# Where the high halves of layer 1's weights come from: ScalarE's casts or converting DMAs

## The chip, the cores and the metric

The kernel runs on one core of a Trainium2 chip. Times are microseconds (us) of device time for one execution. The core's engines run their own instruction streams side by side and wait for each other on semaphores: TensorE (PE, matrix products), VectorE (DVE, elementwise), ScalarE (ACT, elementwise and activation functions), GpSimd (POOL) and SyncE (SP), the last of which only issues DMAs here. POOL issues DMAs too, from a queue of its own.

## The reference

Two layers over a sequence of 256 tokens with 1024 channels, in float32. The change concerns the second, an attention layer with 16 heads of 64 channels. With 256 tokens there is one block of keys, so the block selection is empty and what is left is causal attention:

```
h = rms_norm(x, norm1_g)
q, k, v, z = split(h @ w_in1, 4)                 # w_in1: 1024 x 4096
q = rms_norm(q per head) * 64**-0.5 ; k = rms_norm(k per head)
p = softmax(q k^T - slope * distance, causal)    # per head
x = x + ((p v) * silu(z)) @ w_out1               # w_out1: 1024 x 1024
```

The first layer (pooling, a convolution, gates and two projections) runs before it and is not touched.

## The kernel before

All weights are cut into 49 units of 128 x 2048 float32 values, 1 MB each. SP brings unit n from HBM into `raw`, which has four buffers. A product in full float32 would be slow on TensorE, so for most units the weights and the activations are split in two: a high half (`w_hi`, rounded to the type fp32r) and what is left (`w_lo`, raw minus high), and three fp32r products are summed, `L997`, `L998` and `L999`. `w_hi` and `w_lo` have four buffers each.

Per unit this takes two casts on ScalarE (`cut_hi`, L409, each half a unit) and two subtractions on VectorE (`cut_lo`, L669). Unit n's `raw` buffer is loaded again, with unit n + 4, when both its subtractions are done. Its `w_hi` buffer is free when the products that read it are done (`unit_done`, `slot_free`).

Layer 1 takes these units in this order. Units 29 to 32 are its gate (Z1). Units 33 to 44 are six pairs, here called K0, Q0, V0 (keys, queries and values of heads 0 to 7) and K1, Q1, V1 (heads 8 to 15). Units 45 to 48 are the output projection (O1). A pair is 16 steps on PE (`token_step`), of three products of 128 x 512 each. A unit of O1 is 16 times three products of 128 x 256.

The attention of heads 0 to 7 is woven into K1, Q1 and V1 and that of heads 8 to 15 into the end of V1 and into O1. Every engine goes through the same step numbers (`attention_step`) in its own program order. For each head these follow each other: the scores on PE (L1215), the bias and the maximum on DVE (L907, `head_bias`), the exponential on ACT (L571), the division by the sum on DVE (L913 and L916, `head_scale`), a transpose on PE into the one bank TR (L1225, `head_turn`), the copy out of TR on ACT (L579, `head_turn_out`), the product with the values on PE (L1239), the gate on DVE (L926), a cast on ACT (L583) and a subtraction on DVE (L930). After each K or Q pair come the sums of squares per head: ACT squares one half of the tokens (L616), DVE sums it (L957, `qk_sums`), then ACT squares the other half, into the same tile, which therefore waits for the first sum. POOL takes the reciprocal root (L394, L396) and DVE scales (L967). The scaled keys and queries are transposed on PE (L1194), also into TR, and copied out by ACT (L626).

Two tables say at which of a pair's 16 steps the next pair's two units are cut: `CUT_HI_AT` = (3, 9) for ACT and `CUT_LO_AT` = (5, 11) for DVE. In O1 units 47 and 48 are cut at two more steps. PE starts a pair when the first halves of both its units have been cut, which makes three of the pair's four subtractions:

```
if k % 4 == 0 and t == 0:
    arrived(n, k // 4)
    arrived(n + 1, k // 4)
```

Of the kernel before, what the change touches and what calls it, by code (L numbers as in the profile page):

```python
# [48 lines left out]
KU = [33, 39]  # L49
# [3 lines left out]
O1 = [45 + i for i in range(4)]  # L53
NU = 49

NATIVE = frozenset((0, 5, 7, 9, 11, 13, 15, 17, 21))
ADDED = (22, 25)
WARM = 20
RAW = 4
CUT = 4  # L60
# [14 lines left out]
def cut_index(n):  # L75

    return sum(1 for m in range(n) if m not in NATIVE)
# [10 lines left out]
def stored_at(n):  # L88

    if not PAIRS[0] <= n < O1[0]:  # L90
        return n
    pair, second = divmod(n - PAIRS[0], 2)
    octet, kind = divmod(pair, 3)
    return PAIRS[0] + 3 * (2 * octet + second) + kind


def cut_slot(n):

    return (cut_index(n) - cut_index(Z1[0])) % 3 if n < Z1[0] else (n - Z1[0]) % 4


def released(n):

    return n + 1 if n < PAIRS[0] or n >= O1[0] else PAIRS[(n - PAIRS[0]) // 2] + 2


def slot_free(n):

    if n == Z1[3]:
        return released(OB[3])  # L110
    before = [m for m in CUTS if m < n and cut_slot(m) == cut_slot(n)]
    return released(before[-1]) if before else None
# [6 lines left out]


STEPS = 48
CUT_HI_AT, CUT_LO_AT = (3, 9), (5, 11)
SUM_AT, NORM_AT = (0, 1), (5, 8)
KT_AT, QT_AT = (28, 32), (STEPS - 5, STEPS - 3)

# [95 lines left out]
def hybrid_trunk(nc, xT, w, vec, const, out):  # L221
    with ExitStack() as ctx:
        def sb(name, shape, dt=F32):
            return ctx.enter_context(nc.sbuf_tensor(name, shape, dt))

        def sem(name):
            return ctx.enter_context(nc.semaphore(name))

        raw = sb("raw", [P, RAW, UNIT])
        w_hi = sb("w_hi", [P, CUT, UNIT], F32R)  # L230
# [70 lines left out]
        raw_in = [sem(f"raw_in{i}") for i in range(RAW)]  # L301
        ones_set, pads_set, qs_set = sem("ones_set"), sem("pads_set"), sem("qs_set")
        hi_cut, lo_cut = sem("hi_cut"), sem("lo_cut")
        minus_hi = sem("minus_hi")
        lo_added = [sem(f"lo_added{i}") for i in range(2)]
        unit_done = sem("unit_done")
        sq_ready, folded = sem("sq_ready"), sem("folded")
# [26 lines left out]
        def column(c, n=1):  # L334
            return V_[:, c:c + n]
# [5 lines left out]
        @block.sync  # L341
        def _(sp):
            for i in range(2):
                sp.dma_start(X[:, 4 * i:4 * i + 4, :], xT[:, 4 * i:4 * i + 4, :]).then_inc(x_in[i], 16)
            for n in range(NU):
                m = n - RAW
                if m >= 0:
                    if m in NATIVE:
                        sp.wait_ge(unit_done, m + 1)
                    elif m in ADDED:  # L350
                        for half in range(2):
                            sp.wait_ge(lo_added[half], 16 * ADDED.index(m) + 16)
                    else:
                        sp.wait_ge(lo_cut, 2 * low_cuts(m) + 2)
                sp.dma_start(raw[:, n % RAW, :], w[stored_at(n), :, :]).then_inc(raw_in[n % RAW], 16)
                if n == 3:
                    sp.dma_start(C_[:, :], const).then_inc(const_in, 16)
            for m in range(4):
                sp.wait_ge(x_updated, 4 + m + 1)
                sp.dma_start(out[:, 2 * m:2 * m + 2, :], X[:, 2 * m:2 * m + 2, :]).then_inc(stored, 16)  # L360
            sp.wait_ge(stored, 64)


        @block.gpsimd
        def _(pool):
            nc.gpsimd.memset(ones[:, :], 1.0 / D).then_inc(ones_set, 1)
            nc.gpsimd.memset(eps[:, :], EPS).then_inc(ones_set, 1)
            nc.gpsimd.memset(mhalf[:, :], -0.5).then_inc(pads_set, 1)
            nc.gpsimd.memset(U[:, :, 0:PAD], 0.0).then_inc(pads_set, 1)
            nc.gpsimd.memset(AP[:, :, 0:APAD], 0.0).then_inc(pads_set, 1)  # L370
            pool.wait_ge(vec_in, 16)
            pool.wait_ge(const_in, 16)
            nc.gpsimd.tensor_tensor(qscale[:, :], C_[:, QSC:QSC + KD], column(GQ).to_broadcast([P, KD]),
                                    ALU.mult).then_inc(qs_set, 1)
            pool.wait_ge(pads_set, 3)

            for n in range(BG[1], OA[0]):
                for pair, item in side_items(n):
                    if item > 1:
                        pool.wait_ge(side_ready[pair], item + 1)  # L380
                        if item > 3:
                            pool.wait_ge(side_added[pair][item % 2], 16 * (item // 2 - 1))
                        pool.dma_start(side_v[:, pair, item % 2, :, :], side_ring[:, pair, item % 2, :, :],  # L383
                                       accum_op=ALU.add).then_inc(side_added[pair][item % 2], 16)

            for i, n in enumerate(ADDED):
                for half in range(2):
                    pool.wait_ge(minus_hi, 2 * i + half + 1)
                    pool.dma_start(halves(w_lo, cut_slot(n), half).bitcast(F32), halves(raw, n % RAW, half),
                                   accum_op=ALU.add).then_inc(lo_added[half], 16)  # L390

            for r in range(8):
                pool.wait_ge(qk_ss, r + 1)
                nc.gpsimd.tensor_scalar(sr[:, r % 2, :], ss[:, r % 2, :], EPS, None, ALU.add).then_inc(qk_sr, 1)  # L394
                pool.wait_ge(qk_sr, r + 1)
                nc.gpsimd.tensor_tensor(si[:, r % 2, :], sr[:, r % 2, :], mhalf[:, :], ALU.pow).then_inc(qk_si, 1)  # L396


        @block.scalar
        def _(act):  # L400
            def cut_hi(n):

                if n >= NU or n in NATIVE:
                    return
                act.wait_ge(raw_in[n % RAW], 16 * (n // RAW + 1))
                if slot_free(n):
                    act.wait_ge(unit_done, slot_free(n))
                for half in range(2):
                    nc.scalar.copy(halves(w_hi, cut_slot(n), half), halves(raw, n % RAW, half)).then_inc(hi_cut, 1)  # L409
                    if n in ADDED:  # L410
                        act.wait_ge(hi_cut, 2 * cut_index(n) + half + 1)
                        nc.scalar.mul(halves(w_lo, cut_slot(n), half), halves(w_hi, cut_slot(n), half).bitcast(F32),
                                      -1.0).then_inc(minus_hi, 1)
# [56 lines left out]
            for n in range(1, OA[0] + 1):  # L470
# [6 lines left out]
                if n - 1 in ZA:  # L477
                    i = n - 1 - ZA[0]
# [16 lines left out]
                if n in BG:  # L495
                    i = n // 2
# [21 lines left out]
                if n in ZB or n in ZA:  # L518
                    i = n - ZB[0] if n in ZB else n - ZA[0]
# [116 lines left out]
            for octet in range(2):  # L636
                for u, n in enumerate((KU[octet], QU[octet], VU[octet])):
                    for i in range(16):
                        s = 16 * u + i
                        for half in range(2):  # L640
                            if s == KT_AT[half]:
                                qk_turn_out(octet, 0, half)
                            if s == QT_AT[half]:
                                qk_turn_out(octet, 1, half)
                        attention_step(s + STEPS * (octet - 1))
                        if i in CUT_HI_AT:
                            cut_hi(n + 2 + CUT_HI_AT.index(i))
                    if u < 2:
                        qk_squares(n, octet, u)
                    else:  # L650
                        value_out(octet)
            for s in range(STEPS, STEPS + 40):
                attention_step(s)
                if s == STEPS + 2:
                    cut_hi(O1[2])
                if s == STEPS + 6:
                    cut_hi(O1[3])


        @block.vector  # L660
        def _(dve):
            def cut_lo(n, parts=(0, 1)):

                if n >= NU or n in NATIVE or n in ADDED:
                    return
                s = cut_index(n)
                for half in parts:
                    dve.wait_ge(hi_cut, 2 * s + half + 1)
                    nc.vector.tensor_tensor(halves(w_lo, cut_slot(n), half), halves(raw, n % RAW, half),  # L669
                                            halves(w_hi, cut_slot(n), half).bitcast(F32), ALU.subtract).then_inc(lo_cut, 1)  # L670

# [128 lines left out]
            for n in range(1, OA[0] + 1):  # L800
                if n < OA[0]:
                    cut_lo(n + 2)
                m = n - 1
                if m in BV:
                    i = m // 2
# [15 lines left out]
                if m in ZA:  # L821
                    i = m - ZA[0]
# [158 lines left out]
                                cut_lo(n + 2 + half)  # L981
            for s in range(STEPS, STEPS + 40):
                attention_step(s)
                if s == STEPS + 2:
                    cut_lo(O1[2])
                if s == STEPS + 6:
                    cut_lo(O1[3])
            for m in range(4):
                residual(m, 1)
# [377 lines left out]
```

## Time and profile before

| | |
|---|---|
| median of 3 runs | 341.54 us (341.4 to 341.61) |
| the profiled execution, device time | 341.72 us |
| its span, first to last instruction | 339.9 us |
| PE busy | 330.2 us, 97% of the span |
| DVE / ACT / POOL busy | 266.1 / 226.1 / 37.6 us |
| casts of weights on ACT (L409), whole kernel | 80 of 1045 ns, 79.3 us |
| subtractions on DVE (L669), whole kernel | 76 of 1219 ns, 89.2 us |
| read from HBM | 52.88 MB, 159 GB/s over the span |

The profiled execution lies 1.8 us above its span and 0.2 us above the median of the runs. Busy time on PE is modelled at the ends of matmuls, so whether PE stands still is read from the idle time ahead of an instruction, not from the 97%.

### The profile page before, as it was taken

The page shows a single profiled execution, that of the slowest core. Times are in us where ns is not written, and L with a number is a line of the kernel's source. Part 1 is how long each engine was busy: PE and PEld are TensorE (multiplying, and loading weights), DVE is VectorE, ACT ScalarE, POOL GpSimd, SP SyncE. Part 2 cuts the span into 40 slices and gives each one's busy share as a digit, 9 for nine tenths or more (in the row PEclk, how much of TensorE's full clock was granted, in tenths as well). Part 3 has the DMA queues.
Part 4 walks back from the last instruction along what each step waited for, and adds up shares of the span by engine and source line. Part 5 has one row for each costly group of instructions (what it writes and reads, how often), then busy time and mean ns, then how long its engine had stood idle before and what let it go on. Part 6 is the DMA issues. An engine that isn't in the chain of part 4 may idle for free.

```text
span 339.9 us, 5724 instructions
## 1 busy us (share of the span) xinstructions
PE 330.2 (97%) x2196; PEld 297.9 (88%) x2196; DVE 266.1 (78%) x493; ACT 226.1 (67%) x425; POOL 37.6 (11%) x50
## 2 busy tenths in 40 slices
PE   8999999999999999999989999999999999998995
PEld 8899999998989999989989999988887666787885
DVE  3998988999989999989787799648535776767433
ACT  5756776959799995149885457835757576675430
POOL 0000011223242201001100000004400211200000
PEclk9999999999999999999999999999999999999999
DMA  7987047898999858945959334691463333000003
GB/s 279 393 337 282 1 126 185 264 241 210 289 211 252 271 152 302 222 158 216 214 170 366 120 125 131 253 360 53 196 247 116 133 124 123 2 1 2 0 3 123
DMA packets 11691, 61.63 MB, mean 181 GB/s; under 512 B 1296, under 2 KB 1424, under 8 KB 5392
## 3 DMA queue, kind: packets, MB, share of 16 engines
q1 hardware_dynamic: 8064, 53.78, 43.8%
q0 software_dynamic: 3456, 7.34, 12.3%
q8 instruction: 17, 0.28, 0.3%
q10 hardware_dynamic: 144, 0.15, 0.2%
q14 instruction: 10, 0.08, 0.1%
HBM read 52.88 MB, written 1.05 MB: 159 GB/s over the span
## 4 chain that ended last, share of the span: by engine, by line
PE 55%; DVE 24%; ACT 11%; DMA 6%; issue 3%; SPq 0%; ACTq 0%; DVEq 0%
PE bank L997 14%; PE bank L999 14%; PE bank L998 14%; DVE w_lo L669 8%; DVE scratch L782 4%; PE bank L1031 4%; DVE scratch L787 4%; DMA w_lo<-raw 3%; DMA raw<-w 3%; ACT w_hi L409 3%; PE bank L1057 2%; PE bank L1215 2%; ACT scratch L492 2%; PE bank L1225 2%; ACT side_ring L467 1%
## 5 line engine op out<-in xcount | busy, mean ns | idle before, releaser
L669 DVE TENSOR_TENSOR w_lo<-raw,w_hi 128x1024 fp32r<-128x1024 f32 x76 | 89.2, 1219 | 10.6 <-ACT w_hi L409 10.3
L409 ACT CAST w_hi<-raw 128x1024 fp32r<-128x1024 f32 x80 | 79.3, 1045 | 5.6 <-PE bank L999 3.0
L997 PE MATMUL bank<-h_hi,w_hi 128*128 128x256 f32 x208 | 59.6, 287 | 0.6 <-DVE w_lo L669 0.6
L998 PE MATMUL bank<-h_lo,w_hi 128*128 128x256 f32 x208 | 58.9, 283 | 0.0
L999 PE MATMUL bank<-h_hi,w_lo 128*128 128x256 f32 x208 | 58.8, 283 | 0.0
L1031 PE MATMUL bank<-H,raw 128*128 128x256 f32 x256 | 56.8, 379 | 0.8 <-DMA raw<-w 0.8
L1031 PEld LDWEIGHTS bank<-H,raw 128*128 128x128 f32 x256 | 48.0, 190 | 7.2 <-DMA raw<-w 1.0
L782 DVE SCALAR_TENSOR_TENSOR scratch<-scratch,params 128x256 f32<-128x256 f32 x114 | 47.0, 477 | 4.4 <-ACT scratch L505 4.3
L997 PE MATMUL bank<-ya_hi,w_hi 128*128 128x256 f32 x160 | 47.3, 295 | 0.0
L998 PE MATMUL bank<-ya_lo,w_hi 128*128 128x256 f32 x160 | 45.2, 283 | 0.0
L999 PE MATMUL bank<-ya_hi,w_lo 128*128 128x256 f32 x160 | 45.2, 283 | 0.0
L997 PEld LDWEIGHTS bank<-h_hi,w_hi 128*128 128x128 f32 x208 | 39.9, 192 | 1.7 <-issue 1.6
L998 PEld LDWEIGHTS bank<-h_lo,w_hi 128*128 128x128 f32 x208 | 39.9, 192 | 0.1
L999 PEld LDWEIGHTS bank<-h_hi,w_lo 128*128 128x128 f32 x208 | 39.9, 192 | 0.0
L997 PE MATMUL bank<-w_hi,h_hi 128*128 128x512 f32 x96 | 39.6, 412 | 0.0
L999 PE MATMUL bank<-w_hi,h_lo 128*128 128x512 f32 x96 | 37.6, 392 | 0.0
L998 PE MATMUL bank<-w_lo,h_hi 128*128 128x512 f32 x96 | 37.5, 391 | 0.0
L492 ACT ACTIVATE scratch<-scratch,params 128x256 f32<-128x256 f32 x78 | 32.2, 498 | 0.7 <-DVE scratch L787 0.7
L997 PEld LDWEIGHTS bank<-ya_hi,w_hi 128*128 128x128 f32 x160 | 30.6, 191 | 1.9 <-issue 1.7
L998 PEld LDWEIGHTS bank<-ya_lo,w_hi 128*128 128x128 f32 x160 | 30.6, 191 | 0.2
L999 PEld LDWEIGHTS bank<-ya_hi,w_lo 128*128 128x128 f32 x160 | 30.6, 191 | 0.0
L383 POOL DMA_DIRECT2D side_v<-side_ring x20 | 17.6, 906 | 83.0 <-ACT side_ring L467 78.7
(101 smaller groups left out, 544.9 us busy)
## 6 DMA issues: line engine op xcount, KB each, us to landing
raw<-w SPq DMA_DIRECT2D x49, 1024.0 KB, 5.0
side_v<-side_ring POOLq DMA_DIRECT2D x20, 256.0 KB, 5.9
w_lo<-raw POOLq DMA_DIRECT2D x4, 512.0 KB, 7.7
X<-xT SPq DMA_DIRECT2D x2, 512.0 KB, 5.1
out<-X SPq DMA_DIRECT2D x4, 256.0 KB, 2.7
consts<-const SPq DMA_DIRECT2D x1, 290.0 KB, 13.4
params<-vec ACTq DMA_DIRECT2D x1, 149.0 KB, 4.8
```

What stands on the lines that cost most here:

```text
L383: pool.dma_start(side_v[:, pair, item % 2, :, :], side_ring[:, pair, item % 2, :, :], accum_op=ALU.add).then_inc(side_added[pair][item % 2 ...
L409: nc.scalar.copy(halves(w_hi, cut_slot(n), half), halves(raw, n % RAW, half)).then_inc(hi_cut, 1)
L492: last = nc.scalar.mul(PR[:, 2 * (product % PRODUCTS) + i, :], U[:, c, k:k + S], column(CW + TAPS * c + k))
L669: nc.vector.tensor_tensor(halves(w_lo, cut_slot(n), half), halves(raw, n % RAW, half), halves(w_hi, cut_slot(n), half).bitcast(F32), ALU.s ...
L782: nc.vector.scalar_tensor_tensor(V[:, c, :], U[:, c, k:k + S], column(CW + TAPS * c + k), V[:, c, :], ALU.mult, ALU.add).then_inc(tap, 1)
L787: nc.vector.tensor_tensor(V[:, c:c + 2, :], V[:, c:c + 2, :], PR[:, b:b + 2, :], ALU.add).then_inc(tap, 1)
L997: nc.tensor.matmul(dst, wh, ah, start=start, stop=False, skip_group_check=True)
L998: nc.tensor.matmul(dst, wh, al, start=False, stop=False, skip_group_check=True)
L999: return nc.tensor.matmul(dst, wl, ah, start=False, stop=stop, skip_group_check=True)
L1031: last = nc.tensor.matmul(dst, wr, H[:, k, :], start=start, stop=stop, skip_group_check=True)
L1057: return nc.tensor.matmul(dst, wr, SZ[:, (KD if n in OB else 0) + tile, :], start=start and m % 2 == 0, stop=stop, skip_group_check=True)
L1215: done = nc.tensor.matmul(SC[odd][:, P * t:P * t + keys], qT[r:r + DH, j, c, P * t:P * t + P], kT[r:r + DH, j, c, 0:keys], start=t == 0, s ...
```

## The change

For units 33 to 48 ScalarE casts nothing any more. Instead POOL issues one DMA per unit from the weights in HBM straight into the unit's `w_hi` buffer, and since the two types differ the DMA converts. Each waits until the buffer is free, and signals a semaphore of the buffer (`hi_in`). VectorE's subtraction waits for that and for the raw weights. SP still brings the raw weights of the same units, so that these units are read from HBM twice. VectorE's cuts move to the steps 11 and 14 of a pair, and in O1 to the steps 58 and 62 where they were 50 and 54.

```diff
-CUT_HI_AT, CUT_LO_AT = (3, 9), (5, 11)
+CUT_LO_AT = (11, 14)
...
+            def cast_in(n):
+
+                pool.wait_ge(unit_done, slot_free(n))
+                pool.dma_start(w_hi[:, cut_slot(n), :], w[stored_at(n), :, :]).then_inc(hi_in[cut_slot(n)], 16)
+
+            for n in range(KU[0], KU[0] + 4):
+                cast_in(n)
             for r in range(8):
+                if r % 2 == 0:
+                    for n in (range(37, 39), range(39, 41), range(41, 45), range(45, 47))[r // 2]:
+                        cast_in(n)
                 pool.wait_ge(qk_ss, r + 1)
...
+            for n in O1[2:]:
+                cast_in(n)
...
-                if n >= NU or n in NATIVE:
+                if n >= KU[0] or n in NATIVE:
                     return
...
-                        if i in CUT_HI_AT:
-                            cut_hi(n + 2 + CUT_HI_AT.index(i))
...
-                if s == STEPS + 2:
-                    cut_hi(O1[2])
-                if s == STEPS + 6:
-                    cut_hi(O1[3])
...
-                    dve.wait_ge(hi_cut, 2 * s + half + 1)
+                    if n >= KU[0]:
+                        dve.wait_ge(raw_in[n % RAW], 16 * (n // RAW + 1))
+                        dve.wait_ge(hi_in[cut_slot(n)], 16 * ((n - KU[0]) // CUT + 1))
+                    else:
+                        dve.wait_ge(hi_cut, 2 * s + half + 1)
...
-                if s == STEPS + 2:
+                if s == STEPS + 10:
                     cut_lo(O1[2])
-                if s == STEPS + 6:
+                if s == STEPS + 14:
                     cut_lo(O1[3])
```

The order of VectorE's instructions in the pair K1, from the cut at step 11 to the sum of squares after the pair, before (`w_lo<-raw,w_hi` is a cut, two halves in one row; L913 and L916 are the division for a head; L926 is the gate of a pair of heads; L957 is the sum of squares; in the second gap stands the division for the odd head):

```order
L669 TENSOR_TENSOR w_lo<-raw,w_hi 128x1024 x2
...
L913 RECIPROCAL scratch<-scratch 128x2
L916 TENSOR_SCALAR scratch<-scratch 128x128
L916 TENSOR_SCALAR scratch<-scratch 128x256
L926 TENSOR_TENSOR scratch<-bank,scratch 128x256
...
L957 TENSOR_REDUCE scratch<-scratch 128x8
```

The same place of VectorE's order now (L680 is the cut, L924 and L927 the division, L937 the gate, L968 the sum of squares):

```order
L680 TENSOR_TENSOR w_lo<-raw,w_hi 128x1024 x2
...
L924 RECIPROCAL scratch<-scratch 128x2
L927 TENSOR_SCALAR scratch<-scratch 128x128
L927 TENSOR_SCALAR scratch<-scratch 128x256
L680 TENSOR_TENSOR w_lo<-raw,w_hi 128x1024 x2
L937 TENSOR_TENSOR scratch<-bank,scratch 128x256
...
L968 TENSOR_REDUCE scratch<-scratch 128x8
```

The cut that stood at step 5, between the pair's first two heads, now stands between the divisions of the even and the odd head at step 14, ahead of the gate and of the sum of squares. Q1 reads the same.

POOL's order from the last accumulating DMA of layer 0 to its second pair of roots, before:

```order
L389 DMA w_lo<-raw 128x1024 x4
L394 TENSOR_SCALAR scratch<-scratch 128x8
L396 TENSOR_TENSOR scratch<-scratch,mhalf 128x8
L394 TENSOR_SCALAR scratch<-scratch 128x8
L396 TENSOR_TENSOR scratch<-scratch,mhalf 128x8
L394 TENSOR_SCALAR scratch<-scratch 128x8
```

The same place of POOL's order now (`w_hi<-w` is a converting DMA of one unit):

```order
L390 DMA w_lo<-raw 128x1024 x4
L396 DMA w_hi<-w 128x2048 x6
L405 TENSOR_SCALAR scratch<-scratch 128x8
L407 TENSOR_TENSOR scratch<-scratch,mhalf 128x8
L405 TENSOR_SCALAR scratch<-scratch 128x8
L407 TENSOR_TENSOR scratch<-scratch,mhalf 128x8
L396 DMA w_hi<-w 128x2048 x2
L405 TENSOR_SCALAR scratch<-scratch 128x8
```

Six DMAs (units 33 to 38) stand ahead of the first root and two (39 and 40) ahead of the third, so that a root waits behind their issue.

## Rows read from the trace of the kernel before

**Rows 1.** Busy time by stretch, one pair each (K0, Q0, V0, K1); columns in the heading.

```profile
core 0: us, PE busy (x) PEld busy (x) DVE busy (x) ACT busy (x) POOL busy (x), PEclk, DMA share, GB/s
218.36:229.26 10.90, 10.90 (x50) 9.01 (x49) 5.22 (x5) 4.86 (x6) 0.00 (x0) 1.00 0.94 377
229.26:240.64 11.38, 11.38 (x54) 9.35 (x53) 7.20 (x8) 5.84 (x9) 3.81 (x4) 1.00 0.36 128
240.64:252.95 12.31, 12.31 (x61) 10.23 (x60) 7.20 (x8) 7.38 (x13) 3.80 (x4) 1.00 0.56 205
252.95:267.87 14.92, 14.92 (x79) 10.90 (x78) 9.15 (x31) 10.88 (x26) 0.00 (x0) 1.00 0.28 93
```

**Rows 2.** PE's timeline: start, length, engine, line, operation, [idle before <-releaser].

```profile
269.26 0.49 PE L1225 MATMUL bank<-consts,scratch 128*128 128x128 f32 x3
...
270.61 0.52 PE L1225 MATMUL bank<-consts,scratch 128*128 128x128 f32 x3 [0.16 <-ACT scratch L579]
...
277.89 0.49 PE L1225 MATMUL bank<-consts,scratch 128*128 128x128 f32 x3
...
279.93 0.52 PE L1225 MATMUL bank<-consts,scratch 128*128 128x128 f32 x3 [0.85 <-ACT scratch L579]
...
288.64 0.52 PE L1225 MATMUL bank<-consts,scratch 128*128 128x128 f32 x3 [0.40 <-ACT scratch L626]
...
313.22 0.28 PE L999 MATMUL bank<-ya_hi,w_lo 128*128 128x256 f32 x1
314.39 0.52 PE L1225 MATMUL bank<-consts,scratch 128*128 128x128 f32 x3 [0.90 <-ACT scratch L579]
```

**Rows 3.** VectorE's timeline at the end of K1, columns as in rows 2.

```profile
263.95 2.36 DVE L669 TENSOR_TENSOR w_lo<-raw,w_hi 128x1024 fp32r<-128x1024 f32 x2
266.22 0.28 DVE L907 CUSTOM_DVE_ANT_0 scratch<-consts,bank 128x128 f32<-128x128 f32 x1
...
267.43 0.42 DVE L926 TENSOR_TENSOR scratch<-bank,scratch 128x256 f32<-128x256 f32 x1
...
268.43 0.68 DVE L957 TENSOR_REDUCE scratch<-scratch 128x8 f32<-128x512 f32 x1
```

**Rows 4.** ScalarE's timeline at the start of Q1.

```profile
269.20 0.60 ACT L616 ACTIVATE scratch<-bank 128x512 f32<-128x512 f32 x1 [1.18 <-DVE scratch L957]
...
269.99 0.48 ACT L579 COPY scratch<-bank 128x384 f32<-128x384 f32 x1
```

**Rows 5.** VectorE's timeline at the end of Q1.

```profile
281.89 2.36 DVE L669 TENSOR_TENSOR w_lo<-raw,w_hi 128x1024 fp32r<-128x1024 f32 x2
...
286.38 0.69 DVE L957 TENSOR_REDUCE scratch<-scratch 128x8 f32<-128x512 f32 x1
```

**Rows 6.** ScalarE's timeline in Q1, V1 and O1.

```profile
277.42 1.99 ACT L409 CAST w_hi<-raw 128x1024 fp32r<-128x1024 f32 x2
279.31 0.47 ACT L579 COPY scratch<-bank 128x384 f32<-128x384 f32 x1
...
287.66 0.83 ACT L626 ACTIVATE scratch<-bank,params 128x256 f32<-128x256 f32 x2
```

**Rows 7.** VectorE's timeline in O1.

```profile
310.08 2.36 DVE L669 TENSOR_TENSOR w_lo<-raw,w_hi 128x1024 fp32r<-128x1024 f32 x2 [1.07 <-ACT w_hi L409]
```

**Rows 8.** The page's DMA queues: packets, MB, share of 16 engines' span.

```profile
q1 hardware_dynamic: 8064, 53.78, 43.8%
q0 software_dynamic: 3456, 7.34, 12.3%
```

**Rows 9.** Tile `raw`: SP's loads of 1 MB: issue in ns, then landing.

```profile
L355 SPq DMA_DIRECT2D raw<-w x14: 327/328/328, 203.6 to 284.3; - x14
...
DMA to landing us min/median/max: 4.7/4.8/5.4
```

**Rows 10.** Tile `w_lo`: POOL's issues of the accumulating DMAs, ns min/median/max.

```profile
L389 POOL DMA_DIRECT2D w_lo<-raw x4: 859/859/859, 133.7 to 162.6; - x4
```

**Rows 11.** POOL's timeline in Q0.

```profile
230.19 0.24 POOL L394 TENSOR_SCALAR scratch<-scratch 128x8 f32<-128x8 f32 x1 [66.78 <-DVE scratch L957]
```

More of the change, by code:

```diff
@@ L304, in hybrid_trunk @@
         minus_hi = sem("minus_hi")
+        hi_in = [sem(f"hi_in{i}") for i in range(CUT)]
         lo_added = [sem(f"lo_added{i}") for i in range(2)]
```

## Prediction

> **What bounds the kernel now.** I read the stretches first: in K0, Q0 and V0 PE is busy all the time, at full clock, one product behind the other [rows 1]. Then I looked for PE standing still from K0 to the end. There are four places, all of them transposes that wait for ACT to empty the bank TR: 0.16, 0.85, 0.40 and 0.90 us, 2.3 us in all [rows 2]. So TensorE bounds layer 1, and a ScalarE without its casts can give back no more than about 2.3 us. The chain of waits shows much more time on VectorE and ScalarE from K1 on, but most of that ran beside PE, and only the four waits are lost.
>
> Where each wait comes from matters more than its size. The one at 270.61 begins on VectorE: the sum of squares starts at 268.43, ACT's second square needs it (269.20), then come ACT's cast for the heads and the copy out of TR (269.99), and PE goes on at 270.61 [rows 2 to 4]. From the sum to PE's transpose that is 2.18 us, all of it dependent work. The wait at 288.64 is the same chain one pair later, through ACT's copy L626: 2.26 us from the sum at 286.38 [rows 2, 5, 6]. No cast stands in these two. In the other two a cast does: at 277.42 a cast of 1.99 us holds ACT until the copy at 279.31 [rows 6], and in O1 VectorE's cut at 310.08 waited 1.07 us for ACT's cast, and held up the division behind it [rows 7].
>
> **Taken away.** 32 casts on ACT, which nobody but these two waits feels. The wait at 279.93 goes: 277.89 to 279.93 is 2.04 us between two transposes, while 269.26 to 270.61 is 1.35, of which 0.16 is idle, so 1.19 without a stall. That gives 0.85 us back. At 314.39 the last product before the stall starts at 313.22 and the next thing should start one product (0.12 us) later, at 313.34: 1.05 us back. There VectorE's cut also leaves the spot, for step 62, so nothing comes in its place. Sum: -1.90 us.
>
> **Moved: VectorE's cuts.** This is the term that decides. A pair's two cuts now stand at steps 11 and 14. Nothing changes in K1 up to VectorE's cut at 263.95, since step 11 had a cut before too. Bias and division follow as before, until 267.43. There the gate stood, then the other division, and at 268.43 the sum [rows 3]. Now the second cut starts at 267.43. One cut moves what is behind it by 2.27 us (263.95 to 266.22, the next start). Two things are queued behind it or wait for it:
> - PE's first step of Q1 needs the first half of this cut, at 267.43 + 1.2 = 268.6, where PE is ready at 267.87 [rows 1]. That costs 0.8 us, but it is swallowed by the next.
> - The sum starts at 268.43 + 2.27 = 270.70, and 2.18 us later, at 272.88, PE gets its transpose instead of at 270.61. PE had waited there already, so it has no slack: the whole 2.27 us arrive at PE.
>
> The next pair repeats it. Until the second cut of Q1 everything follows PE's shift (2.27 - 0.85 = 1.42), then the cut comes between the first division and the gate, where it did not stand before (one cut from 281.89 to the sum at 286.38, two now) [rows 5]. PE was idle at 288.64, so again 2.27 us arrive in full. Should PE have had slack in a place that the rows do not show, this term would be smaller, at the least 0; above 2.27 each it cannot get, being one cut. I take both in full: +4.54 us.
>
> In V1 the cuts come at steps 43 and 46, where VectorE has little to do until O1, and in O1 they come ahead of divisions whose transposes are more than a step away: 0.
>
> **Added: 16 converting DMAs on POOL's queue.** Their cost on PE is the lateness of the first half-cut of a pair's second unit. A pair's two casts cannot be issued before the pair two ahead has been computed, since they share buffers, so each must fit into one pair. In Q0: the buffers come free at 229.26, POOL issues each in 0.86 us [rows 10], and at 230.1 bytes begin to move. What a converted MB costs no row shows. Plain loads cost 339.9 x 0.438 / 53.78 = 2.77 us per MB of all 16 engines; the accumulating DMAs cost 339.9 x 0.123 / 7.34 = 5.70 [rows 8]. These are my bounds. I take 2.77: an accumulating DMA must read what it adds to as well, and takes about twice the time; a converting one reads one stream. Besides the two casts up to one raw unit is moving, which the cut just before let go: 3 MB, 8.3 us, to 238.4. A plain load lands 4.7 us after its issue begins, 1.6 us more than its 2.77 of moving and its 0.33 of issue [rows 9], so the second cast lands by 240.0, and its first half is cut by 241.2. V0 begins at 240.64. If half of the raw unit has moved by then it is 239.8. So between 0 and 0.6 us. In V0 the same sum from 240.64 gives 252.6 against 252.95: 0. K1 has 14.9 us of products to cover it [rows 1]: 0. K0 is the crowded place: the 16 engines were 0.94 busy there already, and unit 36 can be cast only from 218.36 on. I estimate that besides its own MB some 1.4 MB of raw units and of unit 35's cast are still to be moved at 219.2: 2.4 MB, 6.6 us, with another raw unit beginning meanwhile some 1 us more, so landed by 228.4 and half cut by 229.6 against 229.26. Between 0 and 0.5 us. I take 0.4 us in all, out of 0 to 1.1.
>
> Two more things happen on POOL. It issues two casts ahead of its roots, so the root at 230.19 slips to about 231.1 and the second by as much [rows 11]; VectorE scales 0.9 us later, and the transposes that need it come seven steps later: 0. And SP's queue gets its raw buffers by the cuts, hence later by the moved steps, but a raw unit is needed a whole pair later: 0.
>
> **Sum.** -1.90 + 4.54 + 0.4 = +3.04 us. On the profiled execution's 341.72 that is 344.8; the median lies 0.18 lower, so 344.6 us, 0.9% slower than now. The ends around it: with 0 for the DMAs and one of the two moved cuts only half felt (1.1 less) 343.1; with 1.1 for the DMAs and a further 1.2 us (one half-cut in O1) 346.5.
>
> **Rivals.**
> - *Converting costs more per MB than loading.* The middle of the two bounds is 4.2 us per MB: 2.77 + 8.4 = 11.2 us of moving in Q0, landing at 230.1 + 11.2 + 1.6 = 242.9, cut by 244.1, 3.5 us late; in V0 3.0 us late; in K0 some 1.5. About 344.2 + 8 = 352. For it: 5.70 on the same queue. Against: one stream instead of two. A rule of the Trainium skill speaks for this rival: the page DMA: Bandwidth & Descriptors, section Bandwidth, gives 6.15 us for a 1 MB load issued from GpSimd, and two of those in a row would land at about 242.4 in Q0, which by it makes Q0 about 3 us late and the time about 350. The 1 MB loads of this trace land in 4.8 us [rows 9], but they are SP's, and no run here shows such a load from GpSimd yet.
> - *It costs as much as accumulating.* 14.2 us of moving per pair: 6.5 us late in Q0, 6 in V0, some 4 in K0, and some 2 in K1 in spite of its length. About 344.2 + 18 = 362. For it: that queue's only rate in this trace.
> - *Not slower: the second cut is covered.* If the chain behind VectorE's second cut did not reach PE, because ACT, free of its casts, runs ahead of it, only the -1.90 would be left: 341.54 - 1.9 + 0.4 = 340.0. It decides in favour as soon as the second cut ends before the pair's last scores are divided, that is if VectorE were 2.3 us ahead at step 14. Against it: VectorE went from 263.95 to 268.43 without a gap [rows 3], and ACT's second square waits for VectorE whatever ACT has to do.
> - *Nothing to be seen.* Parts of both, with one of the two chains felt: 341.5 - 1.9 + 2.3 = 341.9.
>
> **How the numbers follow.** The forecast's case, 342.4 to 347: 0.63. The first rival, 347 to 354: 0.15. The second: 0.10. Not slower by the third: 0.07; the fourth: 0.05. A measurement of this kernel can tell about 0.2% (0.7 us) from no change, so faster 0.07, same 0.05, slower 0.88. A range from 341.7 to 354 holds the forecast's case, the first rival and most of the fourth, some 0.8.
>
> **What would show it.** Right: in the changed profile no cast of weights on ACT after the gate; the transposes at the start of Q1 and of V1 have idle time of 2 us and more ahead of them, where it was 0.16 and 0.40, released by ACT's copies, with VectorE's second cut just ahead of the sum; the waits of 0.85 and 0.90 are gone; converting DMAs land 5 to 9 us after their issue. Wrong: cuts in Q0 and V0 that end at the pair's boundary with PE waiting for them, landings over 10 us, or POOL's issue much longer than 0.86 us (a finer cut of the bytes); on the other side, if the sums after K1 and Q1 start no later, counted from PE's last scores, than before.

## The result and the profile after

The changed kernel takes **347.05 us** (median of 4 runs, 346.67 to 347.11) against 341.58 (341.4 to 341.74) for the kernel before on the same chip: ratio 1.0158, interval 1.014 to 1.0175. That is 5.5 us slower; 344.6 was forecast. The profiled execution took 347.11 us with a span of 345.3, so the two traces lie 5.4 us apart. Lines of the changed kernel stand 11 to 13 higher than in the rows of before.

The page first: engines, the DMA queues, and the DMA issues (KB each, then us from issue to landing).

```profile
PE 332.1 (96%) x2196; PEld 298.9 (87%) x2196; DVE 266.1 (77%) x493; ACT 196.3 (57%) x393; POOL 46.5 (13%) x66
...
q1 hardware_dynamic: 8064, 53.78, 42.2%
q0 software_dynamic: 5760, 24.12, 24.9%
...
L422 ACT CAST w_hi<-raw 128x1024 fp32r<-128x1024 f32 x48 | 47.7, 1043 | 5.7 <-PE bank L1010 3.0
...
raw<-w SPq DMA_DIRECT2D x49, 1024.0 KB, 6.5
w_hi<-w POOLq DMA_DIRECT2D x16, 1024.0 KB, 7.1
```

ACT lost 30 us of busy time, near the 31.6 us of its row of casts (79.3 before, 47.7 now); VectorE did the same work as before. The POOL queue shows what converting costs: 24.9% of 345.3 us is 86.0, less the 12.3% of 339.9 (41.8) that it had before [rows 8], leaves 44.2 us of all 16 engines for 16.78 MB, 2.63 us per MB. SP's plain loads take 0.422 x 345.3 / 53.78 = 2.71. So a converted MB occupies the engines no longer than a plain one.

Now the question of [rows 2]: PE's rows with idle time ahead of them, from K0 to the end. There are five, where there were four.

```profile
241.65 0.47 PE L1008 MATMUL bank<-w_hi,h_hi 128*128 128x512 f32 x1 [0.37 <-DVE w_lo L680]
...
254.42 0.47 PE L1008 MATMUL bank<-w_hi,h_hi 128*128 128x512 f32 x1 [0.65 <-DVE w_lo L680]
...
270.37 0.47 PE L1008 MATMUL bank<-w_hi,h_hi 128*128 128x512 f32 x1 [0.77 <-DVE w_lo L680]
...
274.45 0.52 PE L1236 MATMUL bank<-consts,scratch 128*128 128x128 f32 x3 [1.43 <-ACT scratch L592]
...
293.81 0.87 PE L1236 MATMUL bank<-consts,scratch 128*128 128x128 f32 x3 [2.51 <-ACT scratch L639]
```

Three are products that wait for a cut of VectorE at a pair's start; two are the transposes of [rows 2] at the starts of Q1 and V1, now with 1.43 and 2.51 us where 0.16 and 0.40 stood. The waits of 0.85 and 0.90 are gone. To see what each is worth, the same instructions of PE are compared by their start in both traces:

| instruction of PE | before | after | later by | new since the row above |
|---|---|---|---|---|
| transpose of q and k in Q0 | 237.43 | 237.47 | 0.04 | |
| the same in V0 | 248.61 | 249.25 | 0.64 | +0.60: cast of Q0 late |
| first scores in K1 | 255.08 | 256.65 | 1.57 | +0.93: cast of V0 late |
| transpose at the start of Q1 | 270.61 | 274.45 | 3.84 | +2.27: K1's second cut |
| next scores in Q1 | 280.37 | 283.32 | 2.95 | -0.89: wait of 0.85 gone |
| transpose at the start of V1 | 288.64 | 293.81 | 5.17 | +2.22: Q1's second cut |
| values in V1 | 292.35 | 298.72 | 6.37 | +1.20: see below |
| transpose in O1 | 314.39 | 319.75 | 5.36 | -1.01: wait of 0.90 gone |

**VectorE's second cuts** are where the prediction put them. Its timeline at the ends of K1 and of Q1:

```profile
265.51 2.36 DVE L680 TENSOR_TENSOR w_lo<-raw,w_hi 128x1024 fp32r<-128x1024 f32 x2
...
269.00 2.35 DVE L680 TENSOR_TENSOR w_lo<-raw,w_hi 128x1024 fp32r<-128x1024 f32 x2
271.27 0.42 DVE L937 TENSOR_TENSOR scratch<-bank,scratch 128x256 f32<-128x256 f32 x1
...
272.26 0.68 DVE L968 TENSOR_REDUCE scratch<-scratch 128x8 f32<-128x512 f32 x1
...
288.31 2.35 DVE L680 TENSOR_TENSOR w_lo<-raw,w_hi 128x1024 fp32r<-128x1024 f32 x2
290.58 0.42 DVE L937 TENSOR_TENSOR scratch<-bank,scratch 128x256 f32<-128x256 f32 x1
...
291.57 0.68 DVE L968 TENSOR_REDUCE scratch<-scratch 128x8 f32<-128x512 f32 x1
```

From the first cut of K1 to the sum it was 4.48 us [rows 3]; it is 6.75, and 2.19 us after the sum PE goes on, by the same steps of ACT as before.

**The row nobody forecast** is the 1.20 us behind the long wait. Stretches of V1 (length, busy time of PE, PEld (its weight loads), DVE, ACT, POOL with instructions, then PE's granted clock, the DMA engines' share, GB/s):

```profile
291.00:293.50 2.50, 0.31 (x2) 0.00 (x0) 1.21 (x4) 1.16 (x3) 1.07 (x2) 0.97 1.00 380
293.50:294.50 1.00, 0.69 (x4) 0.72 (x5) 0.51 (x2) 0.46 (x2) 0.83 (x1) 0.50 1.07 418
294.50:295.50 1.00, 1.00 (x4) 0.81 (x4) 1.00 (x2) 0.48 (x1) 0.31 (x2) 0.50 1.01 410
295.50:296.50 1.00, 1.00 (x6) 0.80 (x5) 0.11 (x1) 0.00 (x0) 1.00 (x1) 0.50 1.05 426
296.50:298.00 1.50, 1.50 (x8) 1.23 (x8) 0.00 (x0) 0.48 (x1) 0.59 (x1) 0.92 1.03 415
298.00:300.00 2.00, 2.00 (x14) 1.24 (x13) 0.33 (x1) 0.00 (x0) 0.00 (x0) 1.00 0.61 242
```

PE stood still from about 291.3 to 293.81, and when it went on it had a granted clock of 0.50, the 1.2 GHz level, until 296.5. In that time a product takes 0.63 us (295.34), at full clock 0.39. The Trainium skill (TensorE: Matmul & The Clock Gate, in its part on the HAM clock gate) says that the clock follows how busy PE has been recently; the trace agrees, 0.50 after 2.5 us of standing still.

### The profile page after: what moved, and what is told of

Its sections match the earlier page's. It is cut to its first block, busy times and chain, and to the rows that moved or that the text cites. A ratio compares the mean times of both kernels' runs of the same rounds, so it can differ in the third digit from the quotient of the medians.

```text
span 345.3 us, 5724 instructions
## 1 busy us (share of the span) xinstructions
PE 332.1 (96%) x2196; PEld 298.9 (87%) x2196; DVE 266.1 (77%) x493; ACT 196.3 (57%) x393; POOL 46.5 (13%) x66
## 3 DMA queue, kind: packets, MB, share of 16 engines
q1 hardware_dynamic: 8064, 53.78, 42.2%
q0 software_dynamic: 5760, 24.12, 24.9%
## 4 chain that ended last, share of the span: by engine, by line
PE 55%; DVE 22%; ACT 9%; DMA 9%; issue 3%; SPq 0%; POOL 0%; ACTq 0%; DVEq 0%
PE bank L1008 14%; PE bank L1010 14%; PE bank L1009 14%; DVE w_lo L680 8%; DVE scratch L793 4%; PE bank L1042 4%; DVE scratch L798 4%; DMA w_hi<-w 3%; DMA w_lo<-raw 3%; DMA raw<-w 3%; PE bank L1226 2%; PE bank L1068 2%; ACT w_hi L422 2%; PE bank L1236 2%; ACT scratch L505 2%
## 5 line engine op out<-in xcount | busy, mean ns | idle before, releaser
L680 DVE TENSOR_TENSOR w_lo<-raw,w_hi 128x1024 fp32r<-128x1024 f32 x76 | 89.2, 1219 | 16.9 <-DMA w_hi<-w 13.3
L422 ACT CAST w_hi<-raw 128x1024 fp32r<-128x1024 f32 x48 | 47.7, 1043 | 5.7 <-PE bank L1010 3.0
```

## The experiments

Each was timed beside the kernel before on its chip (medians 341.65 to 341.76). "The changed kernel" is the one of the diff, 347.05 us.

**E1. The changed kernel, VectorE's cuts of K1 and Q1 ahead of the pairs' last divisions.**

```diff
-CUT_LO_AT = (11, 14)
+CUT_LO_AT = (((11, 14), (11, 14), (11, 14)), ((8, 11), (8, 11), (11, 14)))
...
-                            if i == CUT_LO_AT[half]:
+                            if i == CUT_LO_AT[octet][u][half]:
```

> The changed kernel with VectorE's cuts in K1 and Q1 at the steps 8 and 11 instead of 11 and 14, so that only one cut stands between a pair's last scores and its sum of squares; all else, the 16 converting DMAs too, as changed. My theory: the two moved cuts cost 2.27 us each at PE, and the half clock after the long wait before V1 some 1.2 us more; all of that goes, and 347.05 becomes about 341.3, with waits of under 0.5 us ahead of the transposes that start Q1's and V1's chains. Rival, the loss comes from the converting DMAs' traffic: 345 to 347, since the traffic is unchanged.

Measured: 340.96 us (340.55 to 342.7), ratio 0.9986 (0.9973 to 0.9999). PE's waits at the starts of Q1 and V1 are 0.16 and 0.40 again, as before the change:

```profile
242.17 0.47 PE L1008 MATMUL bank<-w_hi,h_hi 128*128 128x512 f32 x1 [0.40 <-DVE w_lo L680]
...
271.77 0.52 PE L1236 MATMUL bank<-consts,scratch 128*128 128x128 f32 x3 [0.16 <-ACT scratch L592]
...
288.90 0.52 PE L1236 MATMUL bank<-consts,scratch 128*128 128x128 f32 x3 [0.40 <-ACT scratch L639]
```

The whole loss of 5.5 us goes with the place of two cuts, and 0.6 us more. Of these 6.1 us the cuts and the half clock are 2.27 + 2.22 + 1.20 = 5.7; in the profiled execution also only one cast was late for PE (0.40 at the start of V0), not two.

**E2. The kernel before with the moved cuts alone.** ScalarE casts everything, no converting DMA.

```diff
-CUT_HI_AT, CUT_LO_AT = (3, 9), (5, 11)
+CUT_HI_AT, CUT_LO_AT = (3, 9), (11, 14)
...
-                if s == STEPS + 2:
+                if s == STEPS + 10:
                     cut_lo(O1[2])
-                if s == STEPS + 6:
+                if s == STEPS + 14:
                     cut_lo(O1[3])
```

> The kernel before with one part of the change alone: VectorE's cuts at the steps 11 and 14 of every pair and 58 and 62 of O1; ScalarE still casts, no converting DMA. My theory: 2 x 2.27 us for the cuts, 1.2 us for the half clock, 1.05 us back in O1 where the cut leaves the division's way, and the wait of 0.85 us behind ScalarE's cast in Q1 stays: 341.58 + 4.7 = 346.3. Rival, the moved cuts cost nothing when the high halves are there in time: 340.5 to 341.6.

Measured: 345.7 us (344.24 to 346.03), ratio 1.0107 (1.0081 to 1.0133). PE's rows with idle time, all there are from K0 on:

```profile
268.72 0.47 PE L997 MATMUL bank<-w_hi,h_hi 128*128 128x512 f32 x1 [0.76 <-DVE w_lo L669]
...
272.80 0.52 PE L1225 MATMUL bank<-consts,scratch 128*128 128x128 f32 x3 [1.43 <-ACT scratch L579]
...
292.17 0.52 PE L1225 MATMUL bank<-consts,scratch 128*128 128x128 f32 x3 [2.51 <-ACT scratch L626]
```

The same waits of 0.76, 1.43 and 2.51 as in the changed kernel; those at the starts of V0 and K1 are missing, so these two belong to the converting DMAs. And the waits of 0.85 and 0.90 are gone **although ScalarE still casts**: the first hint that the casts are not enough to explain them.

**E3. The changed kernel with ScalarE's casts back for units 33 to 40** (K0 to V0 and the pair K1), DMAs from 41 on. VectorE's cuts of the pairs K0 to V0 go back to the steps 5 and 11 with them.

```diff
-CUT_LO_AT = (11, 14)
+CUT_HI_AT = (3, 9)
+CUT_LO_AT = (((5, 11), (5, 11), (5, 11)), ((11, 14), (11, 14), (11, 14)))
...
-                if n >= KU[0] or n in NATIVE:
+                if n >= QU[1] or n in NATIVE:
...
-            for n in range(KU[0], KU[0] + 4):
-                cast_in(n)
...
+                        if octet == 0 and i in CUT_HI_AT:
+                            cut_hi(n + 2 + CUT_HI_AT.index(i))
```

> The changed kernel with the units 33 to 40 cast by ScalarE again at the steps 3 and 9 and cut by VectorE at 5 and 11, so converting DMAs for the units 41 to 48 only; from K1 on as changed. My theory: the lateness of the casts in Q0 and V0 (0.6 and 0.9 us at PE) goes and nothing else, 347.05 - 1.5 = 345.5. Rival, most of the loss is the traffic of the converting DMAs: 342 to 343.5, as half of it goes.

Measured: 345.71 us (344.13 to 345.92), ratio 1.0109 (1.0085 to 1.0132). The waits of 0.37 and 0.65 are gone, the three others stand (0.77, 1.45, 2.52). The converting DMAs' lateness, together with the place of these early cuts, costs 347.05 - 345.71 = 1.3 us, against 1.5 in the table above.

**E4. E3 with the cuts of E1.**

> Both of the other edits together: units 33 to 40 cast by ScalarE as before the change, units 41 to 48 by converting DMAs, VectorE's cuts in K1 and Q1 at the steps 8 and 11. My theory: what is left of the change is its gain, the waits of 0.85 us in Q1 and 1.05 us in O1, so 341.58 - 1.9 = 339.7, faster than both kernels. Rival, converting DMAs beside attention cost something of their own (POOL's roots later, loads later): 341 or more.

Measured: 339.76 us (339.64 to 341.01), ratio 0.9953 (0.9935 to 0.9971): faster than both kernels. Against E1 (340.96) the late DMAs are again worth 1.2 us.

**E5. The changed kernel, only Q1's cuts at 8 and 11.** This asks whether the half clock hangs on the long wait.

```diff
-CUT_LO_AT = (11, 14)
+CUT_LO_AT = (((11, 14), (11, 14), (11, 14)), ((11, 14), (8, 11), (11, 14)))
...
```

> The changed kernel with VectorE's cuts of Q1 alone at steps 8 and 11; K1's stay at 11 and 14. My theory: the second cut of Q1 cost 2.27 us by its place, and PE's standstill of 2.51 us that it caused in V1 was followed by a granted clock of 0.50 that cost 1.2 us more. With the standstill cut to about 0.4 both go: 347.05 - 2.27 - 1.2 = 343.6 us, PE's wait of 1.43 at the start of Q1 stays, and the granted clock in the first 5 us of V1 reads 0.9 or more. Rival: the half clock has nothing to do with the length of the wait ahead of it (it comes at that place in any case): 347.05 - 2.27 = 344.8 us, and 0.50 stands there still.

Measured: 343.02 us (342.95 to 343.36), ratio 1.0041 (1.0026 to 1.0056); 4.0 us off the changed kernel, where the cut alone is 2.27. Laid beside the changed kernel's, its trace is 0.61 us earlier at the first scores in K1 (256.04: one cast less was late), 2.86 at the transpose in V1 (290.95) and 4.06 at the values in V1 (294.66). So 0.61 is the cast, 2.25 the cut, and 1.20 lies between the transpose and the values, where the changed kernel had the half clock. The wait at the start of V1 is 0.40, and the clock stays:

```profile
290.00:291.00 1.00, 0.60 (x4) 0.20 (x3) 0.00 (x0) 1.00 (x4) 0.84 (x3) 1.00 1.00 352
291.00:292.00 1.00, 1.00 (x6) 0.69 (x6) 0.86 (x2) 0.58 (x2) 1.00 (x1) 1.00 0.87 344
292.00:294.00 2.00, 2.00 (x11) 1.64 (x11) 0.85 (x2) 0.48 (x1) 1.83 (x3) 1.00 1.04 414
```

The wait of 1.43 at the start of Q1 is still there (at 273.83), and the profiled execution's mean clock is 1.000: in it no half clock followed that one. With the long wait the drop comes in most executions, not in all: E2's four took 345.69, 345.71 and 346.03 us at mean clocks of 0.994 to 0.995, and 344.24 at 1.000, so the drop is worth about 1.5 us there. All four of the changed kernel had it (0.994 to 0.995). The rival, a half clock that comes at this place in any case, is refuted: E5's four executions kept 0.998 to 1.000. But the long wait is not the only way to a lower clock. One execution of four of E4 (341.01 us) and one of E7 (340.92) also had a mean of 0.994, some 1.2 us above their medians, though the traces of these kernels show PE no wait above 0.41 us from K0 on; where the clock fell in them no trace shows.

**E6. The kernel before with nothing but VectorE's cuts put elsewhere:** K1 and Q1 at 8 and 11, V1 at 11 and 14, O1 at 58 and 62. No converting DMA.

```diff
-CUT_HI_AT, CUT_LO_AT = (3, 9), (5, 11)
+CUT_HI_AT = (3, 9)
+CUT_LO_AT = (((5, 11), (5, 11), (5, 11)), ((8, 11), (8, 11), (11, 14)))
...
-                if s == STEPS + 2:
+                if s == STEPS + 10:
                     cut_lo(O1[2])
-                if s == STEPS + 6:
+                if s == STEPS + 14:
                     cut_lo(O1[3])
```

> The kernel before with ScalarE's casts as they were (no converting DMA at all), and VectorE's cuts alone put elsewhere: K1 and Q1 at 8 and 11, O1 at 58 and 62. Theory A: all that can be won here comes from where VectorE's cuts stand, and ScalarE's casts cost nothing that PE feels: 339.8 us, like the kernel with both, with the waits of 0.85 and 0.90 gone though ScalarE still casts. Theory B, the prediction's reading: these waits are ScalarE's casts; they stay, in Q1 or in O1 or both: 340.7 to 341.6 us.

Measured: 339.84 us (339.58 to 339.94), ratio 0.9943 (0.9927 to 0.996). Theory A. E4 with eight DMAs has 339.76, so with the cuts at these places the casts on ScalarE cost PE nothing that can be measured. In the kernel before, ahead of the cast and the copy of [rows 6], stood VectorE's cut and a head cast that waited for the gate behind it:

```profile
273.73 2.35 DVE L669 TENSOR_TENSOR w_lo<-raw,w_hi 128x1024 fp32r<-128x1024 f32 x2
...
277.10 0.41 ACT L583 CAST ya_hi<-scratch 128x256 fp32r<-128x256 f32 x1 [1.80 <-DVE scratch L926]
```

The same place of ScalarE's timeline in E6:

```profile
275.73 0.41 ACT L584 CAST ya_hi<-scratch 128x256 fp32r<-128x256 f32 x1 [0.28 <-DVE scratch L927]
276.04 2.00 ACT L410 CAST w_hi<-raw 128x1024 fp32r<-128x1024 f32 x2
278.55 0.48 ACT L580 COPY scratch<-bank 128x384 f32<-128x384 f32 x1 [0.52 <-PE bank L1226]
```

The cast of 2 us is there, and the copy behind it now waits 0.52 us for PE, not PE for it. What changed is the row ahead: the cast for the heads waits 0.28 us for VectorE's gate, where it was 1.80. Before, VectorE had its cut at step 5 in front of that gate, and everything on ScalarE came later by it. The cast held PE up only because VectorE had made it late.

**E7. E6, and in K1 and Q1 half of the second cut put off to step 2 of the next pair.**

```diff
-                                cut_lo(n + 2 + half)
+                                cut_lo(n + 2 + half, (0,) if octet and u < 2 and half else (0, 1))
+                        if octet and u and i == 2:
+                            cut_lo(n + 1, (1,))
```

> As the one before (no converting DMA, cuts of K1 and Q1 at 8 and 11), and of the second cut in K1 and in Q1 only the first half stays at step 11; the second half comes at step 2 of the next pair, where the sum of squares is behind it. If the chain sum, ScalarE's square, copy is what PE waits for at the starts of Q1 and V1, VectorE reaches the sums 1.2 us earlier and the waits of 0.16 and 0.41 go: some 0.6 to 0.9 us less than the one before, about 339.1 us. Rival: the second half at step 2 holds up what VectorE does first in the next pair, and PE waits there instead: no gain or up to 1 us more, 339.8 to 340.8.

Measured: 339.75 us (339.4 to 340.92), ratio 0.9949 (0.9931 to 0.9968): no different from E6. The wait of 0.16 went, that of 0.40 stayed:

```profile
285.46 0.69 DVE L958 TENSOR_REDUCE scratch<-scratch 128x8 f32<-128x512 f32 x1 [0.23 <-ACT scratch L617]
```

At the end of Q1 the sum now waits for ScalarE's first square, and that for PE's product: 0.40 us is the chain's own length from the pair's last product, not VectorE's lateness. I had expected 0.6 to 0.9; a miss.

**E8. E7 with converting DMAs for units 41 to 48.**

> As the kernel before this one (cuts of K1 and Q1 at 8 and 11, the second cut split), but the units from 41 on come by converting DMAs, and ScalarE casts only those of layer 1's first octet. If ScalarE's casts in the second octet cost PE nothing, this reads the same as the one before within 0.2%: about 339.1 us. If they cost what the prediction ascribed to them, it is 1 to 1.9 us faster.

Measured: 339.52 us (339.37 to 339.7), ratio 0.9937 (0.9922 to 0.9952). 0.07% below E7, inside the spread. From unit 41 on a converting DMA and a cast cost PE the same: nothing that can be measured.

**E9. E1 with SP held back:** three raw units wait until a pair's casts have landed. **E10** is E1 once more on that chip.

```diff
+LANDED = {39: 36, 40: 38, 42: 40}
...
+                if n in LANDED:
+                    m = LANDED[n]
+                    sp.wait_ge(hi_in[cut_slot(m)], 16 * ((m - KU[0]) // CUT + 1))
                 sp.dma_start(raw[:, n % RAW, :], w[stored_at(n), :, :])
```

> The changed kernel with the cuts of K1 and Q1 at 8 and 11, and SP holds three loads of raw units until a pair's converted ones have landed: unit 39 until 36 is in, 40 until 38, 42 until 40. Theory: the converted halves come late in K0, Q0 and V0 because two raw units move beside them; with the 16 engines to themselves VectorE's second cuts of these pairs end before PE wants them, PE's wait of 0.40 at 242.2 goes and so do its small ones, and the time falls from 341.0 by 0.6 to 1.2 us, towards the 339.8 of the kernels without late units. Rival: they are late by their own bytes and queue (a second DMA of POOL's queue lands late whatever SP does): VectorE still waits for the second one of Q0 until about 240, PE's wait stays, 341.0 or more.

> The kernel beside it without the hold (cuts of K1 and Q1 at 8 and 11), on the same chip for the comparison: 341.0 us.

Measured: E9 344.0 us (342.66 to 344.77), ratio 1.006 (1.0039 to 1.0081); E10 340.61 us (340.17 to 341.25), ratio 0.9966 (0.9954 to 0.9978). VectorE's cuts at the end of Q0 and in K1 in E10, then those of Q0, V0 and K1 in E9:

```profile
240.64 2.36 DVE L680 TENSOR_TENSOR w_lo<-raw,w_hi 128x1024 fp32r<-128x1024 f32 x2 [1.77 <-DMA w_hi<-w]
...
262.29 2.36 DVE L680 TENSOR_TENSOR w_lo<-raw,w_hi 128x1024 fp32r<-128x1024 f32 x2 [2.25 <-DMA w_hi<-w]
```

```profile
235.63 3.55 DVE L684 TENSOR_TENSOR w_lo<-raw,w_hi 128x1024 fp32r<-128x1024 f32 x3
...
249.25 4.81 DVE L684 TENSOR_TENSOR w_lo<-raw,w_hi 128x1024 fp32r<-128x1024 f32 x4 [2.08 <-DMA w_hi<-w]
...
262.85 2.36 DVE L684 TENSOR_TENSOR w_lo<-raw,w_hi 128x1024 fp32r<-128x1024 f32 x2 [3.61 <-DMA w_hi<-w]
266.54 2.36 DVE L684 TENSOR_TENSOR w_lo<-raw,w_hi 128x1024 fp32r<-128x1024 f32 x2 [0.78 <-DMA w_hi<-w]
```

In Q0 the theory holds: with the raw unit held, the second cast lands 7.5 us after its issue instead of 10.0, the cut waits for no DMA any more (in E10 1.77 us), PE has no wait at the starts of V0 and K1, and POOL's issue at the start of K1 comes at 253.48 instead of 254.41. So the second cast of Q0 was late because of what moved beside the two, not by their own bytes alone. In K0 VectorE still waits 3.60 and 4.43 us (3.65 and 4.76 in E10), and in V0 2.08. And the total is the opposite of my expectation: 3.4 us above E10. The held units now move in K1, and there the casts come late:

```profile
254.00:270.00 16.00, 15.64 (x82) 11.12 (x80) 9.01 (x30) 5.78 (x19) 1.67 (x4) 1.00 0.97 380
270.00:290.00 20.00, 18.05 (x95) 12.71 (x96) 14.69 (x46) 8.89 (x29) 3.86 (x5) 0.91 0.61 231
```

The DMA engines are 0.97 busy in K1 (0.86 in E10), VectorE waits 3.61 and 0.78 us for casts and passes it on, PE stands still for 1.79 us ahead of 273.20, and the granted clock falls again (0.91 on average over the 20 us):

```profile
273.20 0.83 PE L1240 MATMUL bank<-consts,scratch 128*128 128x128 f32 x3 [1.79 <-ACT scratch L596]
```

The Trainium skill (DMA: Bandwidth & Descriptors, section "Issuing engines are not separate DMA queues") says that DMAs of the scalar, sync and gpsimd engines run on the same 16 engines and interleave; E9 shows it from both sides.

## Why the prediction was right, and where it was not

The direction and the largest term held; the time was 2.5 us too low. 347.05 lies above both ends of the sum (343.1 and 346.5) and 0.05 us above the band kept for the forecast's own case (342.4 to 347), at the edge of the first rival's, whose mechanism did not come. Two of the signs named for being wrong did show, small: PE waited for cuts at the ends of Q0 and V0, 0.37 and 0.65 us, and landings reached 11.2 us. The 2 us and more ahead of the transpose of Q1 came as 0.77 and 1.43 at two places.

- **The second cuts, +4.54 forecast:** +2.27 and +2.22 measured, and E1 and E5 take them away again. VectorE's place in the chain ahead of PE's transpose was read rightly from rows 2 to 5, and "swallowed by the next" held for the 0.8 (0.77) at the start of Q1.
- **The waits that go, -1.90 forecast:** -0.89 and -1.01 measured. The size was right, the cause only half of it. The step that failed is "In the other two a cast does", with the gain put down to the casts that are taken away: E2 and E6 keep every cast and lose both waits. In Q1 VectorE's cut at step 5 had made ScalarE late, so that its cast of 2 us came in the way; the row ahead of that cast, a head cast that waits for VectorE's gate, was not followed up. In O1 VectorE's cut waited for the cast, as the forecast read it [rows 7], but this held PE up only because the cut stood ahead of the division. It did no harm to the sum, as the change moves those cuts as well: here the right size is luck in part. No run takes the casts away and leaves the cuts where they were, so it is not shown whether that alone would have given the 1.90 back.
- **Late converting DMAs, +0.4 out of 0 to 1.1 forecast:** mis-sized, +0.60 in Q0 (the upper end of its 0 to 0.6) and +0.93 in V0, 1.5 in all (1.2 to 1.3 by E3 and E4). Not the rate failed, that was 2.63 for the 2.77 taken, nor POOL's issue, 0.54 us for the 0.86 taken. What failed is "V0: 0", and for V0 "up to one raw unit is moving" beside two casts, "3 MB". From 241 to 254 the engines moved 375 GB/s for 13.0 us, 4.9 MB, and they were full:

```profile
229.60:241.00 11.40, 11.40 (x55) 9.38 (x54) 6.31 (x8) 2.04 (x4) 4.87 (x6) 1.00 0.80 291
241.00:254.00 13.00, 12.39 (x59) 9.75 (x57) 7.52 (x9) 3.79 (x9) 4.95 (x6) 1.00 0.95 375
```

  Two raw units (issued at 239.0 and 242.7), let go by cuts that had themselves been late, moved beside the two casts of V0, and the second of these landed 11.2 us after its issue. Further, POOL issued its casts not at the pair's boundary but half a us later (229.72 for 229.26, 241.14 for 240.67). In K0 VectorE waited 3.59 and 4.76 us for casts, yet PE had no wait at the start of Q0: nothing of the 0.5 allowed there.
- **Missing: the half clock, +1.2.** No term stood for it. The forecast itself made the wait at the start of V1 2 us and more, and counted it as that wait alone. E5 shows that the drop goes with the wait; 5.39 measured less 3.04 forecast is 2.35: this 1.20 and the 1.13 by which the DMAs were too low.
- **The rivals.** Conversion at 4.2 or 5.7 us per MB fell with the queue's 2.63. The Trainium skill (DMA: Bandwidth & Descriptors, section Bandwidth) has 6.15 us for a 1 MB load from GpSimd, as the span in which the DMA engines are busy with it. From issue to landing this trace has 5.0 us at the least, 7.1 in the middle and 11.2 at the most: the quickest landing is faster than that figure, and the median slower. By the page's figure the time would have been about 350, as the forecast estimated; the measurement decides. The second cut was not covered, and something was to be seen.

A version that beats both kernels is E6: 1.8 us faster than the kernel before, without a converting DMA. Why it is not more is shown by E7: what is left of PE's waits there is 0.40 us.

## What to carry to other kernels

When a wait ends with an engine's long instruction, ask what made that instruction start late before the wait is put down to its length: here 2 us of casts cost nothing once VectorE's cut was out of the way. Work that moves off a busy engine comes with the moves that the new schedule needs, and each is priced by the chain that it is put in front of: two cuts behind which PE waits cost 4.5 us, and taking the casts off ScalarE saved nothing that moving cuts alone does not save (E6). A forecast standstill of TensorE as long as those of 1.8 and 2.5 us seen here needs a second term, for the clock that it may come back with. And transfers beside DMA engines that are 0.9 busy are sized with everything that moves beside them: holding some back only moved the crowd in E9.

## What the runs showed of the hardware

- A DMA from float32 to the type of the high halves moved at the rate of a plain load, 2.63 against 2.71 us per MB of 16 engines, and POOL needed 527 to 597 ns to issue 1 MB of it, less than the 859 ns of an accumulating 0.5 MB.
- After 2.5 us in which PE stood still the granted clock was 0.50, the 1.2 GHz level, for about 3 us in the changed kernel, at a price of 1.2 us; one execution of E2, the same program, kept a mean clock of 1.000, and so did E5's profiled one after a wait of 1.43 us. After 1.79 us in E9 it fell in the profiled execution. One execution each of E4 and E7 had a mean of 0.994 without a wait above 0.41 us in their kernels' traces from K0 on. What decides between these cases stays open.
